# A four-layer decoder on eight cores: GpSimd's second chunk of window sums moved by two steps, and the second tile's first norm begun at another group

## The chip, the cores and the metric
One Trainium2 chip, all eight NeuronCores, one launch. The metric is device time in microseconds of the slowest core. Cores 0 to 3 take the first sequence of 8192 tokens, cores 4 to 7 the second; each core owns 2048 tokens and computes up to 168 tokens ahead of them again, so that no core waits for another.

## The reference, cut to what matters
The model has width 1024 and four layers. Layers 0 and 1 mix tokens by pooling, layers 2 and 3 by attention over a window of 128 tokens; each layer ends in a gated MLP with a causal convolution of width 3. All matmuls of the kernel are in bf16.

```python
def pool_mixer(h, w, scale):
    c = jnp.cumsum(h.astype(jnp.float32), axis=1)
    for gi, win in enumerate((2, 4, 8, 16)):      # 256 channels each
        cg = c[..., gi * GC:(gi + 1) * GC]
        lag = jnp.pad(cg, ((0, 0), (win, 0), (0, 0)))[:, :S]
        pooled.append((cg - lag) / cnt)
    pooled = stack(pooled) - h
    return einsum('bsgc,gcd->bsgd', pooled, w) * scale

def conv_ffn(h, w_up, conv_w, conv_b, w_down):
    u = h @ w_up                                  # 1024 -> 2 x 2816
    u = sum(conv_w[k] * up[:, k:k + S] for k in range(3)) + conv_b
    gate, val = split(u, 2)
    return (silu(gate) * val) @ w_down            # 2816 -> 1024

for l in range(4):
    x = x + mixer_l(rmsnorm(x, norm1_g[l]))
    x = x + conv_ffn(rmsnorm(x, norm2_g[l]), ...)
```

## The kernel before, in words
The residual stream x stays in SBUF, channels on partitions, tokens along the free dimension. Each layer is cut into three tiles of about 700 tokens, so there are twelve tiles, t = 0 to 11; tiles 0 to 5 are pooling layers. A tile is two stages.

The **up stage** has 22 groups, j = 0 to 21. In each TensorE multiplies the normed tile h by one 128-wide piece of w_up for the gate and one for the value (line 756, 32 matmuls). ScalarE takes both out of PSUM with the first convolution tap (line 1089), VectorE adds the other two taps (lines 1457 and 1459), ScalarE applies silu (line 1093), GpSimd multiplies gate and value into G (line 1779) and issues the next weight load.

The **down stage** has 16 groups of 22 matmuls: eight output pieces of 128 channels, each in two halves of the tokens. The first pair is line 779, the others line 766; VectorE adds each to x (line 1466). Weights lie in a ring of four slots wr, which w_up and w_down share. The first four pieces of w_down are loaded during the last groups of the up stage. A further load needs the slot of a piece whose two groups are done: GpSimd waits for the pair and issues (`load_w`, line 1563). So the fifth piece follows the first pair, the sixth the second pair, and the fifth is used by the ninth group, the sixth by the eleventh.

The next tile's mixer is woven into the down stage. Every engine runs the same generator of steps beside its part of the down groups, and a table, written by hand, says how many groups stand ahead of each step. Its first five rows are the ones in which the next tile is a pooling tile:

```python
GROUPS = [
    [0, 2, 1, 1, 1, 1, 1, 1, 1, 0, 2, 2, 1, 2],
    [0, 1, 2, 1, 1, 1, 1, 2, 1, 0, 1, 2, 1, 2],
    [2, 1, 1, 1, 1, 1, 1, 2, 0, 0, 1, 2, 1, 2],
    [2, 1, 1, 2, 1, 0, 2, 1, 0, 0, 1, 1, 2, 2],
    [0, 0, 2, 1, 1, 1, 1, 3, 0, 0, 2, 2, 1, 2],
```

The pooling mixer has steps 0 to 12. The channel groups are taken in the order window 2, 8, 16, 4 (`POOL_ORDER`), in steps 2, 4, 6 and 8 on TensorE (line 563, 8 matmuls each), so window 4 is the last. VectorE makes the sums of windows 2, 8 and 16 (lines 1255, 1265, 1268) and adds the results to x (line 1277). GpSimd makes the window of four tokens for its two chunks of 128 channels, `sums(2)` and `sums(3)`: one addition (line 1635), two more (1638), a scaling (1640) and the subtraction (1643), and in the first tile of a layer 16 columns more (1645). Steps 10 and 11 on TensorE are the sums of squares for the second norm (line 500), behind ScalarE's squares (line 869).

The next tile's first norm is woven into the up stage in the same way: `early_steps` says how many of its steps follow each group. ScalarE makes four blocks of squares (line 869); GpSimd adds them in four instructions a half (lines 1600, 1604, 1607, 1611); TensorE sums over the partitions (line 510); ScalarE takes the root (lines 873, 875); VectorE multiplies out 16 pieces (line 1157), with a copy of the last columns at the end (line 1190). For tiles 1 to 10 one step follows each group from the first on.

Engines work their instructions in program order. What is ahead in GpSimd's order holds up every load behind it.

Of the kernel before, what the change touches and what calls it, by code (L numbers as in the profile page):

```python
# [43 lines left out]
def tile_of(l, m):  # L44
    o0, e = FFN_TILES[l][m]
    ms = o0 - 2 if m == 0 else o0
    mid = (ms - (16 if m == 0 and l < N_A else 0) + e) // 4 * 2
    return o0, e, ms, mid
# [233 lines left out]

def early_steps(t, j):

    return 1 if t > 0 or 7 <= j < 13 else 0 if t == 0 and j < 7 else 2


def build_program():
# [20 lines left out]
    with ExitStack() as st:  # L309
# [554 lines left out]
        def _(e):  # L864
# [207 lines left out]
            def up(t, side):  # L1072
                l, m = TILES[t]
                o0, en, ms, mid = tile_of(l, m)
                W = en - o0
                nA = mid - o0 + 2
                off = 512 - nA
                cwb = l * 132
                for j in range(NFC):
                    us = []  # L1080
                    for gv in range(2):
                        i = (NFC * t + j) * 2 + gv
                        fc = gv * NFC + j
                        u = P.next()
                        us.append(u)
                        if i >= 5:
                            e.wait_ge(mul, (i - 5) // 2 + 1)
                        e.wait_ge(full[u.p], u.f0 + 1)
                        e.activation(out=F_of(i)[:, 0:W], in_=pair(u, off + 2, off + 2 + W), func=AF.Identity, bias=vcol("cb", l * 44 + fc),  # L1089
                                     scale=vcol("cw", cwb + 88 + fc)).then_inc(ev, 1)  # L1090
                    A = F_of((NFC * t + j) * 2)[:, 0:W]
                    e.wait_ge(free[us[0].p], us[0].rel)
                    e.activation(out=A, in_=A, func=AF.Silu).then_inc(sil, 1)  # L1093
                    for _ in range(early_steps(t, j)):
                        next(side, None)
# [441 lines left out]
        def _(e):  # L1537
# [27 lines left out]
            def load_s(u=None):  # L1565
                i = si.n
                if i >= len(splan):
                    return
                si.up()
                ap, n = splan[i]  # L1570
                if u is not None:
                    e.wait_ge(full[u.p], u.f0 + 1)
                e.dma_start(out=sw[i % 2][:, 0:n], in_=ap).then_inc(sfull[i % 2], 16)
# [51 lines left out]
            def pool(t):  # L1625
                l, m = TILES[t]
                o0, en, ms, mid = tile_of(l, m)
                T = 16 + en - ms
                z0 = 16 - ms

                def sums(c):

                    src = hn1[:, c, :]
                    s = psix[:, 16:T]
                    e.tensor_tensor(s, src[:, 16:T], src[:, 15:T - 1], ALU.add).then_inc(pst, 1)
                    for k in (2, 3):
                        e.wait_ge(pst, npt.up())
                        e.tensor_tensor(s, s, src[:, 16 - k:T - k], ALU.add).then_inc(pst, 1)  # L1638
                    e.wait_ge(pst, npt.up())
                    e.tensor_scalar(s, s, 0.25, None, ALU.mult).then_inc(pst, 1)  # L1640
                    e.wait_ge(pst, npt.up())
                    for a, b in [(16, T)] if m > 0 else [(16, z0), (z0 + 16, T)]:
                        z = e.tensor_tensor(src[:, a:b], psix[:, a:b], src[:, a:b], ALU.subtract)
                    if m == 0:
                        z = e.tensor_tensor(src[:, z0:z0 + 16], emean[:, c, :], h16[:, c, :], ALU.subtract)
                    z.then_inc(pdp, 1)
                    e.wait_ge(pdp, npd.up())

                if t > 0:
                    e.wait_ge(mul, NFC * t)  # L1650
                e.wait_ge(pds, 5 * t + 1)
                sums(2)
                yield
                sums(3)
                yield
                for g in range(4):
                    P.next()
                    u = P.next()
                    yield
                    yield  # L1660
                load_s(u)
                P.next(2)
                P.next(2)
                nsq.n += 4
                yield
                yield
                yield
# [78 lines left out]
            def sides(t):  # L1746
                for kind, a, b in side_stages(t):
                    if kind == "kv":
                        yield from kv(a)
                    elif kind == "final":  # L1750
                        yield from final(a)
                    elif kind == "pool":
                        yield from pool(t + 1)
                    else:
                        yield from attn(t + 1)
# [10 lines left out]
            for _ in pool(0):  # L1766
                pass
            for t in range(NT):
# [4 lines left out]
                for j in range(NFC):  # L1773
                    i = (NFC * t + j) * 2
# [20 lines left out]
                if t + 1 < NT:  # L1795
                    g = 0
# [63 lines left out]
```

## Time and profile before

| what | us |
|---|---|
| median of two runs | 2612.68 (2535.08 and 2690.29) |
| the profiled execution's own time | 2534.59 |
| span of its slowest core (core 2) | 2533.0 |
| spans of the other cores | 2519.7 to 2530.0 |
| TensorE busy on core 2 | 2381.6 (94%) |
| VectorE / ScalarE / GpSimd busy | 1836.3 / 1254.7 / 1211.9 |

The span runs from the first to the last instruction of a core, and the execution's own time holds 1.6 us more. The views of the trace are these. The head of the page gives span and busy times. The view of one line says what its engine waited for ahead of it. The timeline gives, in order of time, start, duration, engine, line, operation, tiles and count, and in brackets how long the engine stood idle ahead of it and who released it; neighbours of one kind are merged into one row. The view by stretches gives busy time and count for each engine and the granted TensorE clock as a share of its full 2.4 GHz.

### The profile page before, as it was taken

The numbers are of one execution on the slowest core, as the hardware profiler recorded it, in microseconds if no ns is written. First come the engines' busy times: TensorE is split into PE (matmuls) and PEld (weight loads), VectorE is DVE, ScalarE is ACT, GpSimd is POOL, SyncE is SP. The second block draws the span as 40 slices with busy tenths as digits, with TensorE's granted clock in tenths as the row PEclk, the third lists the DMA queues.
The fourth block names the chain that finished last, engine by engine and source line by source line (L and its number), as shares of the span: only waits on it lengthen the run. The fifth ranks groups of instructions, "written<-read, shape, count | busy, mean of one in ns | idle before, by whom it ended". The sixth has DMA issues, their size and how long they took to land.

```text
span 2533.0 us, 45885 instructions; the slowest of 8 cores (2519.7 to 2533.0 us)
## 1 busy us (share of the span) xinstructions
PE 2381.6 (94%) x16262; PEld 1499.6 (59%) x16262; DVE 1836.3 (72%) x2639; ACT 1254.7 (50%) x2050; POOL 1211.9 (48%) x988
## 2 busy tenths in 40 slices
PE   2998998999999999999899999999989999999998
PEld 1555665665665655665566566666656666665665
DVE  6785795786786884857685878678686866867773
ACT  1551551641633624646464655556465554656451
POOL 4354544544553662836283557435374443626340
PEclk9999999999999999999999999999999999999999
DMA  8456565564565646663367367546635654693583
GB/s 199 81 95 102 87 112 90 91 121 85 96 106 95 107 84 112 108 115 69 58 110 128 57 113 120 102 85 113 108 55 101 112 106 84 110 161 67 91 155 94
DMA packets 69503, 258.68 MB, mean 102 GB/s; under 512 B 7328, under 2 KB 16800, under 8 KB 66208
## 3 DMA queue, kind: packets, MB, share of 16 engines
q0 software_dynamic: 56736, 237.69, 55.1%
q1 hardware_dynamic: 12544, 18.04, 2.7%
q8 instruction: 136, 2.23, 0.4%
q14 instruction: 87, 0.71, 0.1%
HBM read 484.98 MB, written 8.39 MB: 195 GB/s over the span
## 4 chain that ended last, share of the span: by engine, by line
PE 69%; DVE 10%; ACT 8%; issue 5%; POOL 5%; DMA 2%; DVEq 0%; ACTq 0%; SPq 0%; POOLq 0%
PE ps L756 41%; PE ps L766 14%; PE ps L628 4%; PE ps L719 3%; PE ps L779 2%; DVE ft L1457 2%; ACT ft L1089 2%; POOL ft L1638 2%; DVE ft L1459 2%; DMA wr<-w_down 2%; ACT ft L1009 1%; PE ps L500 1%; DVE ft L1386 1%; POOL ft L1640 1%; PE ps L656 1%
## 5 line engine op out<-in xcount | busy, mean ns | idle before, releaser
L756 PE MATMUL ps<-h,wr 128*128 128x342 bf16 (+6 forms) x8448 | 1287.5, 313 | 15.8 <-DVE ft L1459 12.2
L756 PEld LDWEIGHTS ps<-h,wr 128*128 128x128 bf16 x8448 | 821.4, 98 | 476.9 <-issue 40.0
L1779 POOL TENSOR_TENSOR G<-ft 128x732 bf16<-128x732 f32 (+5 forms) x264 | 445.7, 1688 | 585.9 <-DVE ft L1459 502.7
L1089 ACT ACTIVATE ft<-ps,vecs_sb 128x732 f32<-128x732 f32 (+5 forms) x528 | 490.8, 937 | 474.2 <-PE ps L756 467.2
L1457 DVE SCALAR_TENSOR_TENSOR ft<-ps,vecs_sb,ft 128x732 f32<-128x732 f32 (+5 forms) x528 | 501.7, 950 | 173.0 <-ACT ft L1089 169.5
L766 PE MATMUL ps<-G,wr 128*128 128x366 bf16 (+9 forms) x3520 | 560.0, 317 | 26.5 <-DMA wr<-w_down 17.7
L1459 DVE SCALAR_TENSOR_TENSOR ft<-ps,vecs_sb,ft 128x732 f32<-128x732 f32 (+5 forms) x528 | 503.2, 953 | 56.1 <-DVE ft L1457 1.4
L766 PEld LDWEIGHTS ps<-G,wr 128*128 128x128 bf16 x3520 | 338.9, 99 | 238.4 <-issue 60.3
L1563 POOL DMA_DIRECT2D wr<-w_up x264 | 154.2, 584 | 249.0 <-PE ps L766 237.2
L1466 DVE TENSOR_TENSOR x_sb<-ps,x_sb 128x366 f32<-128x366 f32 (+6 forms) x192 | 98.5, 520 | 220.2 <-PE ps L766 161.2
L1093 ACT ACTIVATE ft<-ft 128x732 f32<-128x732 f32 (+5 forms) x264 | 208.2, 789 | 89.2 <-DVE ft L1459 87.2
L869 ACT ACTIVATE ft<-x_sb 128x1464 bf16<-128x1464 f32 (+9 forms) x38 | 48.0, 1321 | 289.0 <-DVE x_sb L1277 251.1
L1708 POOL TENSOR_TENSOR ft<-ft,rden 128x1024 bf16<-128x1024 bf16 (+2 forms) x48 | 102.1, 2128 | 145.0 <-DVE rden L1378 144.1
L1009 ACT ACTIVATE ft<-ps,nmax 128x129 bf16<-128x129 f32 (+2 forms) x384 | 122.3, 381 | 49.1 <-DVE nmax L1367 49.0
L1359 DVE COPY_PREDICATED ps<-masks_sb,ps 128x512 f32<-128x512 uint16 (+2 forms) x136 | 88.9, 691 | 75.6 <-PE ps L656 74.0
L869 ACT ACTIVATE U<-x_sb 128x1464 bf16<-128x1464 f32 (+10 forms) x72 | 98.8, 1374 | 61.0 <-DVE x_sb L1329 43.8
L1157 DVE SCALAR_TENSOR_TENSOR h<-x_sb,vecs_sb,ps 128x366 bf16<-128x366 f32 (+7 forms) x192 | 97.1, 575 | 40.5 <-ACT ps L875 40.5
L719 PE MATMUL ps<-h,sw 128*128 128x384 bf16 (+3 forms) x768 | 119.0, 310 | 6.6 <-ACT ft L1009 6.3
L628 PE MATMUL ps<-U,sw 128*128 128x384 bf16 (+3 forms) x768 | 114.9, 308 | 0.6 <-DVE mark L1428 0.6
L1367 DVE TENSOR_REDUCE nmax<-ps 128x4 f32<-128x516 f32 (+2 forms) x136 | 94.6, 695 | 14.8 <-DVE ps L1365 0.9
L719 PEld LDWEIGHTS ps<-h,sw 128*128 128x128 bf16 x768 | 72.6, 98 | 53.3 <-issue 20.7
L1695 POOL TENSOR_TENSOR ft<-ft,masks_sb 128x1024 bf16<-128x1024 bf16 x46 | 97.8, 2125 | 13.1 <-ACT ft L990 12.7
(101 smaller groups left out, 1938.9 us busy)
## 6 DMA issues: line engine op xcount, KB each, us to landing
wr<-w_up POOLq DMA_DIRECT2D x264, 512.0 KB, 5.8
wr<-w_down POOLq DMA_DIRECT2D x92, 704.0 KB, 8.1
sw<-w_q POOLq DMA_DIRECT2D x12, 1024.0 KB, 9.5
sw<-w_o POOLq DMA_DIRECT2D x12, 1024.0 KB, 9.9
x_sb<-xT SPq DMA_DIRECT2D x2, 2928.0 KB, 12.7
sw<-w_pool POOLq DMA_DIRECT2D x6, 512.0 KB, 9.1
x_sb<-xT SPq DMA_DIRECT2D x4, 752.0 KB, 11.5
yT<-x_sb SPq DMA_DIRECT2D x16, 170.0 KB, 5.0
```

What stands on the lines that cost most here:

```text
L628: z = e.matmul(pair(u, col, col + n), lhsT=wv[:, k, cl * 128:(cl + 1) * 128], rhs=hna[:, k, ac + o:ac + o + n], start=k == 0, stop=k == 7)
L719: z = e.matmul(pair(u, 0, b - a), lhsT=wv[:, c, dl * 128:(dl + 1) * 128], rhs=h[:, c, a - ms:b - ms], start=c == 0, stop=c == 7)
L756: z = e.matmul(pair(u, col, col + n), lhsT=uw[:, k, gv, :], rhs=h[:, k, a:a + n], start=k == 0, stop=k == 7)
L766: z = e.matmul(bank(u, 0, n), lhsT=dw[:, f, :], rhs=G[:, f, a - o0:b - o0], start=f == 0, stop=f == NFC - 1)
L869: e.activation(out=buf[:, 0:4 * n].rearrange("p (c t) -> p c t", c=4), in_=x_sb[:, cs:cs + 4, t0 + HX:t0 + HX + n], func=AF.Square).then_i ...
L1009: z = e.activation(out=ebuf[n_ % 3][0:nq, i, 0:129], in_=heads(u, nq)[:, k, 0:129], func=AF.Exp, bias=nmax[0:nq, n_ % 2, i:i + 1], accum_o ...
L1089: e.activation(out=F_of(i)[:, 0:W], in_=pair(u, off + 2, off + 2 + W), func=AF.Identity, bias=vcol("cb", l * 44 + fc), scale=vcol("cw", cw ...
L1093: e.activation(out=A, in_=A, func=AF.Silu).then_inc(sil, 1)
L1457: e.scalar_tensor_tensor(A, pair(u, off + 1, off + 1 + W), vcol("cw", cwb + 44 + fc), A, ALU.mult, ALU.add).then_inc(cv1, 1)
L1459: e.scalar_tensor_tensor(A, pair(u, off, off + W), vcol("cw", cwb + fc), A, ALU.mult, ALU.add).then_inc(free[u.p], 1)
L1563: e.dma_start(out=wr[i % NSLOT][:, 0:n], in_=ap).then_inc(wfull[i % NSLOT], 16)
L1779: e.tensor_tensor(G[:, j, 0:W], F_of(i)[:, 0:W], F_of(i + 1)[:, 0:W], ALU.mult).then_inc(mul, 1)
```

## The change
Two edits. In the pooling generator of GpSimd, `sums(3)` moves from step 1 to step 3; step 1 is now empty. In `early_steps` the first tile's up stage now takes no step behind groups 0 to 3, one behind groups 4 to 16 and two behind groups 17 to 21; before it was none behind 0 to 6, one behind 7 to 12 and two behind 13 to 21. The other tiles keep one a group.

```diff
 def early_steps(t, j):
 
-    return 1 if t > 0 or 7 <= j < 13 else 0 if t == 0 and j < 7 else 2
+    return 1 if t > 0 or 4 <= j < 17 else 0 if j < 4 else 2
...
                 sums(2)
                 yield
-                sums(3)
-                yield
-                for g in range(4):
+                yield
+                for i in range(4):
                     P.next()
                     u = P.next()
                     yield
+                    if i == 0:
+                        sums(3)
                     yield
                 load_s(u)
```

GpSimd's order at the start of tile 0's down stage, before; wr2, wr3, wr0 and wr1 are the slots, and the first load is the fifth piece of w_down:

```order
L1643 TENSOR_TENSOR U<-ft,U 128x732
L1635 TENSOR_TENSOR ft<-U 128x732
L1638 TENSOR_TENSOR ft<-ft,U 128x732 x2
L1640 TENSOR_SCALAR ft<-ft 128x732
L1643 TENSOR_TENSOR U<-ft,U 128x732
L1563 DMA wr2<-w_down 128x2816
L1563 DMA wr3<-w_down 128x2816
```

And now:

```order
L1643 TENSOR_TENSOR U<-ft,U 128x732
L1563 DMA wr2<-w_down 128x2816
L1635 TENSOR_TENSOR ft<-U 128x732
L1638 TENSOR_TENSOR ft<-ft,U 128x732 x2
L1640 TENSOR_SCALAR ft<-ft 128x732
L1643 TENSOR_TENSOR U<-ft,U 128x732
L1563 DMA wr3<-w_down 128x2816
```

The second chunk (lines 1635 to 1643) stands behind the load of the fifth piece, and still ahead of the sixth. The orders of tiles 1 and 4 change in the same way.

GpSimd's order at the same place of tile 3, before; here the fifth piece goes into wr0 and the sixth into wr1:

```order
L1643 TENSOR_TENSOR U<-ft,U 128x732
L1563 DMA wr0<-w_down 128x2816
L1635 TENSOR_TENSOR ft<-U 128x732
L1638 TENSOR_TENSOR ft<-ft,U 128x732 x2
L1640 TENSOR_SCALAR ft<-ft 128x732
L1643 TENSOR_TENSOR U<-ft,U 128x732
L1563 DMA wr1<-w_down 128x2816
```

And now:

```order
L1643 TENSOR_TENSOR U<-ft,U 128x732
L1563 DMA wr0<-w_down 128x2816
L1563 DMA wr1<-w_down 128x2816
L1635 TENSOR_TENSOR ft<-U 128x732
L1638 TENSOR_TENSOR ft<-ft,U 128x732 x2
L1640 TENSOR_SCALAR ft<-ft 128x732
L1643 TENSOR_TENSOR U<-ft,U 128x732
```

The chunk stands behind two loads, the fifth and the sixth piece. Tile 2 changes in the same way.

ScalarE's order in tile 0's up stage, before, from the last block of squares (line 869) to the root (873, 875); two rows of lines 1089 and 1093 are a group:

```order
L869 ACTIVATE U<-x_sb 128x1464
L1089 ACTIVATE ft<-ps,vecs_sb 128x734 x2
L1093 ACTIVATE ft<-ft 128x734
L1089 ACTIVATE ft<-ps,vecs_sb 128x734 x2
L1093 ACTIVATE ft<-ft 128x734
L873 ACTIVATE ps<-ps,epsc 128x732
L875 ACTIVATE ps<-ps 128x732
```

And now:

```order
L869 ACTIVATE U<-x_sb 128x1464
L1089 ACTIVATE ft<-ps,vecs_sb 128x734 x2
L1093 ACTIVATE ft<-ft 128x734
L1089 ACTIVATE ft<-ps,vecs_sb 128x734 x2
L1093 ACTIVATE ft<-ft 128x734
L1089 ACTIVATE ft<-ps,vecs_sb 128x734 x2
L1093 ACTIVATE ft<-ft 128x734
L873 ACTIVATE ps<-ps,epsc 128x732
L875 ACTIVATE ps<-ps 128x732
```

Between the last squares and the root, where GpSimd's additions and TensorE's sum (line 510) belong, three groups lie now instead of two. On TensorE line 510 stands behind groups 9 and 12 now, where it stood behind 12 and 14.

## Rows read from the trace of the kernel before

**Rows 1.** The head of the page.

```profile
span 2533.0 us, 45885 instructions; the slowest of 8 cores (2519.7 to 2533.0 us)
...
PE 2381.6 (94%) x16262; PEld 1499.6 (59%) x16262; DVE 1836.3 (72%) x2639; ACT 1254.7 (50%) x2050; POOL 1211.9 (48%) x988
```

**Rows 2.** The view of line 766: what TensorE waited for ahead of it (us, times).

```profile
  DMA wr<-w_down: 17.7, 4
```

**Rows 3.** Timeline of TensorE, down stage of tile 0: start, us, engine, line.

```profile
199.31 3.50 PE L766 MATMUL ps<-G,wr 128*128 128x358 bf16 x22 [0.62 <-DVE x_sb L1466]
...
221.14 3.67 PE L766 MATMUL ps<-G,wr 128*128 128x376 bf16 x22
231.18 5.32 PE L766 MATMUL ps<-G,wr 128*128 128x358 bf16 x22 [6.38 <-DMA wr<-w_down]
236.34 1.41 PE L563 MATMUL ps<-U,sw 128*128 128x366 bf16 x8
237.58 7.00 PE L766 MATMUL ps<-G,wr 128*128 128x376 bf16 x44
```

**Rows 4.** Busy us (count): PE, PEld, DVE, ACT, POOL; PEclk, DMA share, GB/s.

```profile
150.00:160.00 10.00, 6.94 (x35) 3.85 (x36) 4.75 (x8) 5.22 (x6) 4.96 (x5) 0.83 0.59 93
170.00:180.00 10.00, 9.68 (x63) 5.81 (x62) 9.58 (x13) 5.26 (x6) 3.62 (x5) 1.00 0.49 86
231.00:237.00 6.00, 5.82 (x27) 3.25 (x28) 0.39 (x1) 0.00 (x0) 0.00 (x0) 0.67 1.04 150
290.00:310.00 20.00, 20.00 (x131) 12.57 (x130) 16.10 (x18) 11.87 (x14) 16.89 (x15) 1.00 0.66 110
```

**Rows 5.** Timeline of GpSimd, down stage of tile 0.

```profile
208.19 1.58 POOL L1643 TENSOR_TENSOR U<-ft,U 128x732 bf16<-128x732 f32 x1
209.91 2.63 POOL L1635 TENSOR_TENSOR ft<-U 128x732 f32<-128x732 bf16 x1
...
222.01 1.68 POOL L1563 DMA_DIRECT2D wr<-w_down  x3 [0.60 <-POOL U L1643]
```

**Rows 6.** Timeline of TensorE, down stages of tiles 1, 2, 3 and 4.

```profile
413.97 9.56 PE L766 MATMUL ps<-G,wr 128*128 128x366 bf16 x44 [5.92 <-DMA wr<-w_down]
...
590.72 6.51 PE L766 MATMUL ps<-G,wr 128*128 128x366 bf16 x22 [3.83 <-DVE x_sb L1466]
...
780.45 5.08 PE L766 MATMUL ps<-G,wr 128*128 128x348 bf16 x22 [2.23 <-DMA wr<-w_down]
...
954.20 5.25 PE L766 MATMUL ps<-G,wr 128*128 128x366 bf16 x22 [3.19 <-DMA wr<-w_down]
```

**Rows 7.** Timeline of TensorE, up stage of tile 0.

```profile
153.06 0.47 PE L510 MATMUL ps<-G,ones_sb 128*128 128x366 bf16 x1 [3.46 <-POOL G L1611]
```

**Rows 8.** w_down issues at 222.0, 222.6, 582.0, 595.0: count, KB, median us to landing.

```profile
wr<-w_down POOLq DMA_DIRECT2D x1, 704.0 KB, 8.9
...
wr<-w_down POOLq DMA_DIRECT2D x2, 704.0 KB, 11.4
...
wr<-w_down POOLq DMA_DIRECT2D x1, 704.0 KB, 6.6
...
wr<-w_down POOLq DMA_DIRECT2D x1, 704.0 KB, 8.1
```

**Rows 9.** Timeline of GpSimd, down stages of tiles 1, 3 and 4.

```profile
405.33 1.68 POOL L1563 DMA_DIRECT2D wr<-w_down  x3 [0.60 <-POOL U L1643]
...
758.10 0.61 POOL L1563 DMA_DIRECT2D wr<-w_down  x1 [0.60 <-POOL U L1643]
...
772.00 1.67 POOL L1563 DMA_DIRECT2D wr<-w_down  x3 [2.02 <-issue]
...
946.32 1.67 POOL L1563 DMA_DIRECT2D wr<-w_down  x3 [0.60 <-POOL U L1643]
```

**Rows 10.** Waits of TensorE, up stage of tile 1 (us, times, longest).

```profile
PE ps L756 <- DVE ft L1459: 0.5, 2, 0.3
```

**Rows 11.** Timeline of SyncE at the start.

```profile
39.47 13.73 SPq L1830 DMA_DIRECT2D x_sb<-xT  x2
```

## The prediction
> **What bounds the kernel now.** I read the head of the page first: the slowest core spans 2533.0 us, all eight lie between 2519.7 and 2533.0, and TensorE is busy 2381.6 us of it, 94% [rows 1]. So only what makes TensorE wait, or run at a lower clock, can be worth anything; what an engine beside it does for longer or shorter is free until it is late for TensorE. Then I read line 766, the second layer's matmuls (G times w_down): its idle time has a releaser that is a transfer, w_down, four times and 17.7 us together [rows 2]. Then the timeline of TensorE, for where these four are, and the timeline of GpSimd at the same places, for why the transfer is late.
>
> Down stage of tile 0: after the first eight of its sixteen groups (22 matmuls each) TensorE ends at 224.81, stands for 6.38 us until a w_down slot has landed, and starts at 231.18 [rows 3]. The same 22 matmuls that take 3.50 us at 199.31 take 5.32 us behind the stall. The reader is to see the cause of that in the granted clock: 0.67 from 231 to 237, between the levels of 1.2 and 2.4 GHz, behind a stretch of standing [rows 4]. GpSimd's timeline tells why w_down came late [rows 5]: it ends the first chunk of four-token sums at 208.19 + 1.58 = 209.77, begins the second at once, ends it at 221.41, and only then, at 222.01, issues three w_down loads in a row. The slot had been free since the first pair of groups ended, at 199.31 - 0.62 = 198.7 [rows 3]. The load is late because its issue stands behind 11.5 us of arithmetic that TensorE needs only in its last pooling step, at 236.34.
>
> The same stall stands in tiles 1, 3 and 4, at 413.97, 780.45 and 954.20: 5.92, 2.23 and 3.19 us. Tile 2 has one at 590.72 of 3.83 us, but VectorE releases it, not a transfer [rows 6]. In the up stage of tile 0, TensorE waits 3.46 us at 153.06 for a sum of squares from GpSimd, line 1611 [rows 7].
>
> **Part 1: the second chunk of sums, two steps later.** It removes nothing and adds nothing; the same five instructions of 11.5 us stand behind one w_down issue that they stood ahead of (tiles 0, 1 and 4: the first load of the stage; tiles 2 and 3, where that one was already between the chunks: the second). What waits in the new order is cheap: each load waits for a pair of groups that ended long before, as 198.7 against 210.
>
> Tile 0. The load of the fifth w_down is issued at 209.77 + 0.60 (the pause that stands ahead of the issue at 222.01) = 210.4. How long it takes in this place the old kernel shows in tile 2, where a single load is issued between the chunks at 581.99: 6.6 us to landing, against 8.9 for the first of the train at 222.0 [rows 8]. So it lands by 210.4 + 6.6 = 217.0, at the latest 219.3, and TensorE asks for it at 224.81. The stall of 6.38 us goes, and with it the slow 22 matmuls, 5.32 - 3.50 = 1.82: together 8.2 us.
> What is late next? The sixth w_down. Its issue now stands behind the sums: 210.4 + 0.6 (issue) + 11.5 + 0.6 = 223.1, 1.1 us later than the whole train left before. As first of a shorter train it takes 8.1 us (the one at 595.0, tile 2) to 8.9, and lands at 231.2 to 232.0. TensorE gets there after groups 9 and 10 and a pooling step: 224.8 + 3.5 + 1.2 (236.34 to 237.58) + 3.5 = 233.0. It fits by 1.0 to 1.8 us. The pooling step between wants the sums at 228.3; they end at 222.5.
>
> Tile 1. The train leaves at 405.33 [rows 9], so the first chunk ended 12.1 us earlier, at 393.2; issue at 393.8, landed by 400.4 to 402.7, wanted at 413.97 - 5.92 = 408.05 [rows 6]. Gain 5.92, and 9.56 us for 44 matmuls against 2 x 3.50 in tile 0: 2.56; together 8.5 us. The sixth leaves at 406.5 and lands by 414.6 to 415.4; wanted at 408.05 + 7.0 + 1.2 = 416.3. It fits by 0.9 to 1.7.
>
> Tile 3. Here the fifth was issued at 758.10 already, and the stall at 780.45 is for the sixth, which left at 772.00 behind the second chunk [rows 6, 9]. Now it leaves right behind the fifth, at 758.7. Even as second of a train (rows 8 give 11.4 as the middle of two, so 13.9 for the second beside 8.9 for the first) it lands by 772.6, wanted at 778.2. Gain 2.23 + (5.08 - 3.40) = 3.9, with 3.40 for 22 matmuls of 348 columns, scaled from 3.50 and 358.
> Tile 4. The train left at 946.32 [rows 9]; the fifth now leaves one chunk and pause earlier, at 934.2, and lands by 943.1 against 954.20 - 3.19 = 951.0 wanted. Gain 3.19 + (5.25 - 3.50) = 4.9. The sixth leaves at 947.4, lands by 956.3; wanted behind two groups and a pooling step, at 951.0 + 8.2 = 959.2.
> Tile 2. No transfer is waited for, and VectorE's lateness at 590.72 has nothing to do with an issue: 0. From below, the chunk starts one issue later and could hold VectorE longer: -1; from above, the stall goes altogether: 3.83 + 3.01 (6.51 - 3.50). I take 0, by the row, whose releaser is VectorE.
> Sum of part 1: 8.2 + 8.5 + 0 + 3.9 + 4.9 = 25.5 us.
>
> A rule speaks against the margins. Rows first: between the chunks of sums, beside VectorE's own sums, the issue at 758.1 took 0.61 us and the load at 582.0 landed in 6.6 [rows 8, 9]. The Trainium skill, SBUF — State Buffer, section "SBUF: two separate sides", says that a transfer issued from GpSimd cannot get its descriptors written while VectorE holds the port that the two share. By that rule the fifth load could slide by one VectorE instruction, which changes nothing, and so could the sixth, whose margin is 1.0 us: that is rival A below.
>
> **Part 2: early steps of tile 0 from group 4, one a group up to 16.** The instructions stay the same: four squares, eight GpSimd additions, two sums on TensorE, one root, 16 norm products. What moves is the distance between them. Before, GpSimd's last addition and TensorE's second sum stood one group apart, because groups from 13 on took two steps; now they stand two groups apart, as in every later tile, where no such wait appears: in the whole up stage of tile 1 TensorE's only waits are 0.5 us for VectorE [rows 10]. Squares at group 4 need the second piece of x: the two loads' row on SyncE ends at 39.47 + 13.73 = 53.2, the second of them waits for the first to land [rows 11], and group 4 is at about 96.
> The price of the stall: from 150 to 160 TensorE starts 35 matmuls, where tile 1 does 131 in 20 us from 290 to 310; 65.5 - 35 = 30.5 missing, at 0.153 us each 4.7 us (the clock was 0.83 there) [rows 4]. What is late next is VectorE: it is busy 9.58 of 10 us from 170 to 180 [rows 4], and three products a group now come in three groups (17 to 19) instead of four, with one product and the copy left for group 20. At 0.58 us a product beyond TensorE's pace the backlog is smaller than before, so of the late waits I give back 0.5. Bounds: 2 us (VectorE takes most of it) and 6.6 us (the 4.7 and all that groups 14 to 21 take over tile 1's pace). I take 5.2, near the row of the stall.
>
> **Sum.** 25.5 + 5.2 = 30.7 us. Against the profiled execution's own time, 2534.59 us, of which 1.6 lie around the span: 2503.9 us. The median shown, 2612.68, is the mean of 2535.08 and 2690.29; the profiled execution stands with the lower one, and so does my number. As all cores have the same order, the slowest gains what core 2 gains; the quickest, 2519.7, is still ahead of it.
>
> **The rivals.**
> A. The wait moves to the sixth w_down (tiles 0 and 1, margins of 1 us). For it: it leaves 1.1 us later than before, and TensorE comes 8 us earlier. Against: three first-of-train landings of 8.1 to 8.9. If it lands like the second of a train, 13.9 us after 223.1 = 237.0 against 233.0, the stall is 4.0 and the slow matmuls 1.8, in tile 1 the same: 11.6 us lost, gain 19, 2515.5 us.
> B. The start gives nothing, since VectorE fills what the stall leaves: for it the 9.58 of 10; against it, that the work is spread over more groups. 30.7 - 4.5 = 26.2, 2508.4 us.
> C. Slower: GpSimd's second chunk takes the place of the load. TensorE's last pooling step waits for it in five tiles. Place: 228.3 in tile 0, where it ends at 222.5, so 5.8 to spare; 415.0 against 405.9 in tile 1, 9.1. With some 7 to spare in each, it decides once the chunk takes over 18.5 us instead of 11.5, and it costs more than the 30.7 beyond 18.5 + 6.1 = 24.6. At 28 us it would be 5 x 9.5 - 30.7 = 17 us slower, 2551 us. Against: VectorE's work beside it is the same as at 209.91, where it took 11.5.
> D. The order does more than I count (tile 2's stall goes too, the later w_up loads leave earlier): 2496.
>
> **How the numbers follow.** Forecast 0.62, A 0.20, B 0.11, C 0.02, D 0.05. The range takes in A and D with their spread and the bounds of part 2, and leaves a part of A's worst and C out: 2492 to 2521. About 2% is what a measurement of this kernel can tell from no change, here 50 us. Only a doubled D would pass it below (0.03), only C above (0.02); the rest, 0.95, lies within.
>
> **What would show it.** In the changed profile line 766 has no wait for w_down in the down stages of tiles 0 to 4, and the 17.7 us are gone; GpSimd's w_down issue stands between lines 1643 and 1635; landing of that one 6.6 to 8.9 us; no wait of TensorE's line 563 for GpSimd; the stall of 3.8 us in tile 2 stays; line 510 has no wait for line 1611. Wrong: a wait for w_down two groups later (A), line 563 waiting for line 1643 (C), waits for line 1459 at groups 18 to 21 of over 3 us (B).

## The result, and the profile after

Some executions of every kernel here are slowed on one die by a lower granted clock, and all times and ratios below leave them out. The changed kernel takes 2507.3 to 2512.1 us, with a mean of 2509.2, and the kernel before 2532.1 to 2536.8 us on the same chip, with a mean of 2534.3. The ratio is 0.9901, with a 95% interval of 0.9888 to 0.9914: a gain of 1.0% that is clear of the noise, though under the 2% from which a change is called faster here. The profiled execution of the changed kernel took 2509.77 us. The prediction was 2503.9, in a range of 2492 to 2521.

The head of the page of the changed kernel:

```profile
span 2508.2 us, 45881 instructions; the slowest of 8 cores (2496.1 to 2508.2 us)
...
PE 2367.8 (94%) x16258; PEld 1494.5 (60%) x16262; DVE 1836.0 (73%) x2639; ACT 1254.6 (50%) x2050; POOL 1211.3 (48%) x988
```

The span and mean granted clock of three of its cores:

```profile
core 0: 2508.2 us, clock 0.994
core 2: 2500.8 us, clock 0.994
core 7: 2496.1 us, clock 0.995
```

The cores lay 13.3 us apart before [rows 1]; now they lie 12.1 apart. Core 2 went from 2533.0 to 2500.8, which is 32.2 us. But the slowest core is another one now, core 0, and from slowest to slowest it is only 24.8 us. Where that difference of 7 us comes from is most of what follows.

First, line 766 on the slowest core, the view of [rows 2]:

```profile
  issue: 37.0, 89
  DVE x_sb L1466: 10.5, 8
```

The releaser w_down, 17.7 us in four waits, is gone (these two lines are all the waits that it lists). TensorE's timeline in the down stage of tile 0, changed kernel, the view of [rows 3] (start, length, engine, line, operation; in brackets the wait ahead of it). The edit moved the lines at the end of the source by one, so the multiplication that was line 1779 is line 1780 here:

```profile
194.81 0.47 PE L779 MATMUL ps<-G,wr 128*128 128x358 bf16 x2 [1.10 <-POOL G L1780]
...
216.62 1.68 PE L563 MATMUL ps<-U,sw 128*128 128x366 bf16 x8 [1.04 <-DVE U L1268]
218.13 7.00 PE L766 MATMUL ps<-G,wr 128*128 128x376 bf16 x44
224.97 1.41 PE L563 MATMUL ps<-U,sw 128*128 128x366 bf16 x8
226.22 7.00 PE L766 MATMUL ps<-G,wr 128*128 128x376 bf16 x44
```

GpSimd's timeline there, the view of [rows 5]:

```profile
205.19 1.58 POOL L1643 TENSOR_TENSOR U<-ft,U 128x732 bf16<-128x732 f32 x1
207.37 0.61 POOL L1563 DMA_DIRECT2D wr<-w_down  x1 [0.60 <-POOL U L1643]
208.00 1.53 POOL L1635 TENSOR_TENSOR ft<-U 128x732 f32<-128x732 bf16 x1
...
216.82 1.58 POOL L1643 TENSOR_TENSOR U<-ft,U 128x732 bf16<-128x732 f32 x1
219.00 1.14 POOL L1563 DMA_DIRECT2D wr<-w_down  x2 [0.60 <-POOL U L1643]
```

The fifth w_down is issued at 207.37, between the chunks. The eighth and ninth group now stand in one row of 44 matmuls at 218.13, with 7.00 us; before, the ninth waited 6.38 us and took 5.32. The second chunk ends at 218.40; the last pooling step at 224.97 does not wait for it. The sixth w_down leaves at 219.00. The changed kernel's DMA issues, the view of [rows 8], in three short stretches that hold the fifth (207.37), the sixth (219.0) and one of tile 2 (562.0); the last column is us from issue to landing:

```profile
wr<-w_down POOLq DMA_DIRECT2D x1, 704.0 KB, 7.3
...
wr<-w_down POOLq DMA_DIRECT2D x1, 704.0 KB, 8.6
...
wr<-w_down POOLq DMA_DIRECT2D x1, 704.0 KB, 9.1
```

So the sixth lands at 227.6, and is wanted at 226.22 + 3.5 = 229.7, when the second half of the last row above begins. TensorE's timeline of the changed kernel in tiles 1 to 4, beside [rows 6]:

```profile
393.13 10.41 PE L766 MATMUL ps<-G,wr 128*128 128x366 bf16 x66
...
571.28 5.25 PE L766 MATMUL ps<-G,wr 128*128 128x366 bf16 x22 [4.36 <-DVE x_sb L1466]
...
756.83 3.41 PE L766 MATMUL ps<-G,wr 128*128 128x348 bf16 x22
...
916.05 0.78 PE L563 MATMUL ps<-U,sw 128*128 128x366 bf16 x4 [0.20 <-DVE U L1268]
...
917.72 10.40 PE L766 MATMUL ps<-G,wr 128*128 128x366 bf16 x66
```

The stalls of 5.92, 2.23 and 3.19 us are gone, and the matmuls that stood behind them run through. The one at 571.28 that VectorE releases has stayed, 4.36 us now. In the up stage of tile 0 the second sum over the partitions no longer waits (there is no bracket, against 3.46 us in [rows 7]), and the granted clock stays at 1.00 where it was 0.83 [rows 4]. TensorE's timeline of the changed kernel:

```profile
140.75 0.32 PE L510 MATMUL ps<-G,ones_sb 128*128 128x366 bf16 x1
140.90 7.64 PE L756 MATMUL ps<-h,wr 128*128 128x360 bf16 x48
```

Its busy time by stretch, with the columns of [rows 4]:

```profile
140.00:160.00 20.00, 19.60 (x126) 11.95 (x125) 16.16 (x20) 14.21 (x16) 8.44 (x8) 1.00 0.54 99
```

In the stages behind tile 4 no instruction was moved, and yet their times changed. TensorE's timeline through the last up stage into the last down stage, slowest core of the changed kernel:

```profile
2368.11 37.29 PE L756 MATMUL ps<-h,wr 128*128 128x342 bf16 x256 [2.71 <-DMA wr<-w_up]
2406.98 28.01 PE L756 MATMUL ps<-h,wr 128*128 128x342 bf16 x192 [1.58 <-DMA wr<-w_up]
2439.75 5.48 PE L779 MATMUL ps<-G,wr 128*128 128x512 bf16 x19 [4.76 <-DMA wr<-w_down]
```

The same place (the first matmuls of the last down stage) on the slowest core of the kernel before:

```profile
2464.29 5.92 PE L779 MATMUL ps<-G,wr 128*128 128x512 bf16 x20 [3.35 <-DMA wr<-w_down]
```

On this core only w_down was waited for before, 3.35 us; now core 0 waits for w_up too, 2.71 and 1.58 us, and 4.76 for w_down. By stages, from the first matmul of a stage to the first of the next, the account of the slowest cores (core 2 before, core 0 after) is, in us:

| stage | before | after | difference | forecast |
|---|---|---|---|---|
| up, tile 0 | 123.5 | 118.5 | -5.0 | -5.2 |
| down, tile 0 | 72.5 | 65.8 | -6.7 | -8.2 |
| down, tile 1 | 72.7 | 64.1 | -8.6 | -8.5 |
| down, tile 2 | 70.2 | 69.5 | -0.7 | 0 |
| down, tile 3 | 66.4 | 61.8 | -4.6 | -3.9 |
| down, tile 4 | 71.1 | 65.1 | -6.0 | -4.9 |
| up, tile 11 | 105.8 | 111.8 | +6.0 | 0 |

The up stages of tiles 1 to 4 are the same within 0.01 us, and the stages of tiles 5 to 10 are 0.8 longer in sum. For the stages up to the end of tile 4 the forecast was 30.7 us and 31.7 came; 6.8 were lost behind.

### The profile page after: what moved, and what is told of

Read it like the earlier page. It is cut to its first block, busy times and chain, and to the rows that moved or that the text cites. A ratio compares the mean times of both kernels' runs of the same rounds, so it can differ in the third digit from the quotient of the medians.

```text
span 2508.2 us, 45881 instructions; the slowest of 8 cores (2496.1 to 2508.2 us)
## 1 busy us (share of the span) xinstructions
PE 2367.8 (94%) x16258; PEld 1494.5 (60%) x16262; DVE 1836.0 (73%) x2639; ACT 1254.6 (50%) x2050; POOL 1211.3 (48%) x988
## 3 DMA queue, kind: packets, MB, share of 16 engines
q8 instruction: 136, 2.23, 0.3%
## 4 chain that ended last, share of the span: by engine, by line
PE 68%; DVE 12%; ACT 9%; issue 6%; DMA 3%; POOL 1%; DVEq 0%; ACTq 0%; SPq 0%; POOLq 0%
PE ps L756 40%; PE ps L766 15%; PE ps L628 4%; PE ps L719 3%; DVE ft L1457 2%; PE ps L779 2%; ACT ft L1089 2%; DVE ft L1459 2%; ACT ft L1009 2%; DVE U L1265 1%; PE ps L500 1%; DMA sw<-w_q 1%; PE ps L656 1%; DVE U L1268 1%; ACT U L1009 1%
## 5 line engine op out<-in xcount | busy, mean ns | idle before, releaser
L766 PE MATMUL ps<-G,wr 128*128 128x366 bf16 (+9 forms) x3518 | 547.1, 313 | 9.1 <-DVE x_sb L1466 8.8
L1359 DVE COPY_PREDICATED ps<-masks_sb,ps 128x512 f32<-128x512 uint16 (+2 forms) x136 | 88.8, 691 | 74.3 <-PE ps L656 72.5
L719 PEld LDWEIGHTS ps<-h,sw 128*128 128x128 bf16 x768 | 72.7, 98 | 53.5 <-issue 21.0
## 6 DMA issues: line engine op xcount, KB each, us to landing
sw<-w_o POOLq DMA_DIRECT2D x12, 1024.0 KB, 11.5
x_sb<-xT SPq DMA_DIRECT2D x2, 2928.0 KB, 12.8
```

The costliest lines, as they stand in the source:

```text
L719: z = e.matmul(pair(u, 0, b - a), lhsT=wv[:, c, dl * 128:(dl + 1) * 128], rhs=h[:, c, a - ms:b - ms], start=c == 0, stop=c == 7)
L766: z = e.matmul(bank(u, 0, n), lhsT=dw[:, f, :], rhs=G[:, f, a - o0:b - o0], start=f == 0, stop=f == NFC - 1)
```

## The experiments

**Each part alone.** The first run keeps the early steps as before, the second keeps the sums.

```diff
 # e1_sums: the changed kernel, but
-    return 1 if t > 0 or 4 <= j < 17 else 0 if j < 4 else 2
+    return 1 if t > 0 or 7 <= j < 13 else 0 if t == 0 and j < 7 else 2
```

> Part 1 alone: the second chunk of sums at step 3, tile 0's early steps as before. My theory (the waits for w_down are made by GpSimd's order, and the cores then run in step and lose some time to each other in the last up stage): the w_down waits of tiles 0, 1, 3 and 4 are gone, tile 0's down stage is shorter by 8 us, tile 1's by 8.6, tile 3's by 4.6, tile 4's by 6; the up stage of tile 0 keeps its 123.5 us; the last tile's up stage takes 107 to 111 us on the slowest cores instead of 106; the time is 2510 to 2514 us, 21 to 25 below before. Rival (the late loss comes from the early steps, or is a thing of its own): the last up stage stays at 106 to 107 on all cores, and the time is 2507 to 2509.

```diff
 # e2_steps: the kernel before, but
-    return 1 if t > 0 or 7 <= j < 13 else 0 if t == 0 and j < 7 else 2
+    return 1 if t > 0 or 4 <= j < 17 else 0 if j < 4 else 2
```

> Part 2 alone: early steps of tile 0 from group 4, the sums at step 1. My theory: the up stage of tile 0 takes 118 us instead of 123.5 on all cores, the w_down waits of tiles 0, 1, 3 and 4 stay (11 to 18 us a core), so that the cores still lie some 10 us apart within a pair; the last up stage stays at 106 to 107 us on every core, and the time is 2528 to 2531 us. Rival (the early steps bring the late loss): the last up stage takes 108 to 112 on some cores and the time is 2532 to 2535.

Measured, as a ratio to the kernel before with its 95% interval: e1_sums 0.9924 [0.9907, 0.9942], at 2514.6 to 2516.0 us; e2_steps 0.9984 [0.9972, 0.9996], at 2526.6 to 2532.2. Their product is 0.9908, and both parts together gave 0.9901 [0.9888, 0.9914]. TensorE's timeline of e1_sums still has the stall of the up stage:

```profile
152.30 0.47 PE L510 MATMUL ps<-G,ones_sb 128*128 128x366 bf16 x1 [3.46 <-POOL G L1611]
```

What line 766 waits for in e2_steps still has its w_down, with the time and the number of waits:

```profile
  DMA wr<-w_down: 17.7, 4
```

The down stages of e1_sums are 64.1 us in tile 0 (1.7 shorter than with both parts), 64.1 in tile 1, 61.8 in tile 3 and 65.0 in tile 4. Its last up stage takes 111.9 us on core 0 and 110.9 on core 5, against a highest of 107.2 before. So part 1 takes the waits away and the late loss comes with it. Its rival (late stage at 106 to 107, time 2507 to 2509) is wrong; my own theory had 107 to 111 and 2510 to 2514, and both came 1 us higher. e2_steps is less clean: I had expected 106 to 107 us for its last up stage on every core, and two cores took 108.2 and 108.4, which is where its rival put some of them. Its mean of 106.9, against 106.5 before and 108.4 in e1_sums, and its median time of 2530.8 us, below the rival's 2532 to 2535, say that the early steps bring little of the loss.

**The cores of a pair, in step or apart.** All eight cores run the same program, but before they did not run it alike. What line 766 waited for in the kernel before, on core 0:

```profile
  DMA wr<-w_down: 18.1, 4
```

And on core 1:

```profile
  DMA wr<-w_down: 10.7, 4
```

The cores 0 and 1, 2 and 3, and so on are called pairs here. The first matmul of tile 5's up stage tells how far two neighbours have come. Its start counts from the core's own first instruction; that all cores begin at the same moment is taken for granted and not shown. Of the six rows that follow only the starts are read: a row is cut where the stretch asked for ends, so its length and count can be a part. TensorE's timeline of the kernel before, core 0:

```profile
985.36 9.95 PE L756 MATMUL ps<-h,wr 128*128 128x368 bf16 x63
```

Core 1 of the same kernel:

```profile
972.59 12.59 PE L756 MATMUL ps<-h,wr 128*128 128x368 bf16 x80
```

The changed kernel, core 0:

```profile
955.63 6.54 PE L756 MATMUL ps<-h,wr 128*128 128x368 bf16 x41
```

The changed kernel, core 1:

```profile
955.01 7.16 PE L756 MATMUL ps<-h,wr 128*128 128x368 bf16 x45
```

The kernel e7_offset (below), core 0:

```profile
965.89 9.33 PE L756 MATMUL ps<-h,wr 128*128 128x368 bf16 x59
```

And its core 1:

```profile
971.75 12.59 PE L756 MATMUL ps<-h,wr 128*128 128x368 bf16 x80
```

The two are 12.8 us apart before, 0.6 after, and 5.9 in e7_offset. My new theory was that cores in step ask for their loads at one time and get them later. Two tests: bring back an offset, and take bytes away.

```diff
 # e7_offset: the changed kernel, but (t is the number of the next tile)
                 sums(2)
                 yield
+                if t in (1, 2):
+                    sums(3)
                 yield
...
-                    if i == 0:
+                    if i == 0 and t not in (1, 2):
                         sums(3)
```

> The changed kernel, with the second chunk back at step 1 in the down stages of tiles 0 and 1 only. It brings back two waits for w_down, in which the two cores of a pair (0 and 1, 2 and 3, and so on) lose unlike times. My theory (the late loss is made by the two cores of a pair running in step): from the first up stage to the end of tile 4 the cores take 897 to 903 us instead of 887, some 5 us apart in each pair, and the rest up to the last down stage takes 1476 to 1478.5 us in the mean of the cores, nearer to the 1476.1 of the kernel before than to the 1479.9 of the changed kernel; the time is 2519 to 2523 us. Rival (the late part is slower for another reason, such as the time at which it begins): the mean of the rest stays at 1479 to 1481 and the time is 2522 to 2527.

```diff
 # e4_quarter: the changed kernel, but
-                        e.dma_start(out=w[:, 0:SLOT], in_=dr["w_down"][l, NSLOT + q]).then_inc(lfull[q], 16)
+                        e.dma_start(out=w[:, 0:SLOT // 4], in_=dr["w_down"][l, NSLOT + q][:, 0:SLOT // 4]).then_inc(lfull[q], 16)
```

> The changed kernel, in which the four additional pieces of w_down that are loaded in the last tile's up stage are loaded by a quarter only; their matmuls use what lies in the rest of the buffers. My theory (the loss in the last up stage is the transfers' own rate, with all cores at it at once): the waits for w_up and w_down in the last up stage are gone, the stage takes 106 us or less on all cores, the spans of the cores lie within 4 us, and the time is 2500 to 2505 us. Rival (it is GpSimd's order or VectorE that is late there): the stage keeps 107 to 112 us.

Measured: e7_offset 0.9958 [0.9942, 0.9974], 2521.7 us in the median; e4_quarter 0.9895 [0.9879, 0.9910], 2507.7 us. The table has all kernels of this study, from the profiled execution of each, the eight cores' timelines read as above: how far the four pairs are apart at tile 5; the early part (first up matmul to tile 5's up stage); the rest, up to the last down stage; and the last up stage in it. Mean and highest of eight cores, in us.

| kernel | pairs apart | early, mean / highest | rest, mean / highest | last up, mean / highest |
|---|---|---|---|---|
| before | 9.9 to 13.7 | 912.7 / 918.8 | 1476.2 / 1478.7 | 106.5 / 107.2 |
| e2_steps | 10.3 to 13.1 | 908.8 / 914.8 | 1476.3 / 1477.5 | 106.9 / 108.4 |
| e7_offset | 5.9 to 9.0 | 901.7 / 906.3 | 1477.0 / 1478.4 | 106.6 / 107.2 |
| after | 0.6 to 1.6 | 886.8 / 887.4 | 1479.9 / 1484.1 | 108.6 / 111.8 |
| e1_sums | 0.4 to 1.5 | 892.0 / 892.5 | 1480.7 / 1485.9 | 108.4 / 111.9 |
| e3_from0 | 0.3 to 1.1 | 886.2 / 886.9 | 1479.5 / 1482.3 | 108.2 / 109.7 |
| e10_early | 0.2 to 1.6 | 886.8 / 887.5 | 1479.9 / 1484.0 | 108.4 / 112.7 |
| e4_quarter | 0.5 to 1.9 | 886.8 / 887.4 | 1478.7 / 1481.9 | 106.6 / 107.2 |
| e9_short | 1.0 to 2.2 | 882.2 / 882.9 | 1479.2 / 1483.6 | 107.7 / 110.8 |
| e11_all | 1.1 to 2.4 | 882.9 / 884.2 | 1479.0 / 1482.4 | 107.9 / 110.7 |
| e5_spread | 0.8 to 2.5 | 887.0 / 887.4 | 1481.9 / 1486.2 | 111.1 / 113.2 |
| e8_best | 1.0 to 2.6 | 884.3 / 884.7 | 1482.6 / 1485.8 | 111.1 / 114.2 |

The three kernels whose pairs are 6 us or more apart need 1476.2 to 1477.0 for the rest, the nine in step 1478.7 to 1482.6. Each row comes from one profiled execution, but the others agree: the mean of the eight spans is 2525.4 us over 28 executions of the kernel before and 2503.2 over 7 of the changed one, 22.2 apart, where the early part alone gained 25.9. Some 3.7 us are lost behind there too. The loads point the same way, by little. From issue to landing, in the mean of all weight loads of the eight cores that are issued between tile 5's up stage and the last up stage, they take 6.83, 6.89 and 6.85 us in before, e2_steps and e7_offset, and 6.90 to 7.19 in the nine in step; the w_up loads of the last up stage take 6.70 before and 6.99 after.

e7_offset, which is the changed kernel with two stalls put back, falls to the first group, as the theory said (1476 to 1478.5) and against the rival (1479 to 1481); its early part was forecast at 897 to 903 on the cores and came at up to 906.3. Two things it leaves open. All eight cores come into step in the changed kernel, so it does not tell whether the other core of the pair matters or any of the seven. And it also begins the rest 15 us later; that a late start alone would do it is not ruled out, though e1_sums starts 5 us later than the changed kernel and gains nothing (1480.7).

e4_quarter says which loads are slow in the last up stage: with three quarters of four of them left out, the stage is at 106.6 again in the mean and 107.2 at most, and its waits for w_up are gone. Not all of the forecast came. The stage was to take 106 us or less on all cores (105.3 to 107.2 came), the spans were to lie within 4 us (7.1), and the time is 2507.7 and not 2500 to 2505. The other late stages, which hold none of these loads, kept their loss (1478.7 - 106.6 = 1372.1 us for the rest without the last up stage, against 1371.3 in the changed kernel and 1369.7 before), and the wait for w_down at the stage's end stayed at 4.68 us, as TensorE's timeline of e4_quarter shows:

```profile
2436.88 8.32 PE L779 MATMUL ps<-G,wr 128*128 128x512 bf16 x30 [4.68 <-DMA wr<-w_down]
```

The Trainium skill, HBM Reference, section "Specifications (TRN2)", says that the two cores of a domain share its bandwidth. The runs fit with this: the loss goes away when the cores are apart (1476.2 to 1477.0 us), and in the last up stage when they ask for less (106.6 us). That it is the memory of a pair, and not another thing that the cores share, no run here separates.

**Where the additional loads stand.** The four loads of the last up stage follow groups 3, 7, 11 and 15. They were moved later and earlier:

```diff
 # e5_spread: the changed kernel, but (e10_early: (0, 4, 8, 12) and j // 4)
-                    if t == NT - 1 and j in (3, 7, 11, 15):
-                        q = (j - 3) // 4
+                    if t == NT - 1 and j in (6, 10, 14, 18):
+                        q = (j - 6) // 4
```

> The changed kernel, with the four additional loads of w_down in the last up stage issued behind groups 6, 10, 14 and 18 instead of 3, 7, 11 and 15. The quarter-size run showed that their transfers make the loss in this stage. My theory (the rate over the whole stage is what lacks, and a start three groups later only pushes the loads into the last w_down loads): the last up stage stays at 107 to 112 us and the time within 2 us of the changed kernel. Rival (the first one meets a leftover of the stage before, and later is better): the stage takes 106 to 107 us and the time is 2505 to 2507.

> The changed kernel, with the four additional loads of the last up stage behind groups 0, 4, 8 and 12 instead of 3, 7, 11 and 15. The run with 6, 10, 14, 18 lengthened the stage to 111.1 us in the mean of the cores (108.5 in the changed kernel), and the run with a quarter of the bytes shortened it to 106.6. My theory (the stage lacks transfer rate where these loads meet the last four of w_down, issued from group 18 on): the mean of the stage is 106.5 to 108 us, and the time 2506 to 2509 us. Rival (place does not matter, only bytes): 108 to 109 and the time as in the changed kernel, 2507 to 2512.

Measured: e5_spread 0.9914 [0.9896, 0.9932], 2511.4 us, the stage at 111.1 in the mean; e10_early 0.9899 [0.9883, 0.9916], 2507.7 us, the stage at 108.4. Both times lie within the noise of the changed kernel, so it is the stage that decides. Later is worse there, 2.5 us in the mean: within the 107 to 112 that I had expected of e5_spread, but for the highest core (113.2), and against its rival. Earlier is no better, within 0.2 us of the changed kernel, where I had expected 106.5 to 108; there the rival holds. Moved later, the loads run into the last w_down loads, and the wait for these grows, here in TensorE's timeline of e5_spread, core 6:

```profile
2441.22 11.75 PE L779 MATMUL ps<-G,wr 128*128 128x512 bf16 x43 [8.22 <-DMA wr<-w_down]
```

**What is left in tile 0.** The changed kernel shows two small waits that were not there before: 1.10 us for GpSimd at 194.81 and 1.04 for VectorE at 216.62. One step behind every group, from the first:

```diff
 # e3_from0: the changed kernel, but
-    return 1 if t > 0 or 4 <= j < 17 else 0 if j < 4 else 2
+    return 1
```

> The changed kernel with one early step behind every group from the first, as the other tiles have it. My theory (what is left in tile 0 is VectorE's backlog from three norm products a group in groups 17 to 19): TensorE's wait for line 1780 at the start of the down stage (1.1 us) goes, VectorE's products are done by group 19, the up stage of tile 0 takes 117 to 118 us and the down stage 64.5 instead of 65.8; the time is 1 to 3 us below the changed kernel. Rival (the backlog is harmless, the waits come from GpSimd's own lateness): the same 65.8 and the same time within 1 us.

Measured: 0.9892 [0.9870, 0.9913], two runs at 2506.8 and 2507.2 us, an interval that overlaps the changed kernel's. The up stage takes 117.7 to 118.9 us (forecast 117 to 118), which is no gain, the down stage 64.1 instead of 65.8, and the wait for line 1780 is gone. VectorE ends the last product and the copy behind it 4.6 us before the down stage begins (180.9 and 185.5), in the changed kernel 1.3 us after (188.3 and 187.0), so the 1.7 us are its backlog from three norm products a group, as forecast. About half of it is lost again in tile 2, whose down stage takes 70.3 us in the mean instead of 69.4: the early part of the table is only 0.6 us shorter.

**The stall of tile 2.** VectorE is late there. GpSimd's second chunk was left out in this one stage, but for 16 columns, and what follows computes with the values that stand there:

```diff
 # e9_short: the changed kernel, but in GpSimd's sums
+                    if t == 3 and c == 3:
+                        e.tensor_tensor(src[:, z0:z0 + 16], emean[:, c, :], h16[:, c, :], ALU.subtract).then_inc(pdp, 1)
+                        e.wait_ge(pdp, npd.up())
+                        return
```

> The changed kernel, in which GpSimd leaves out the second chunk of four-token sums in the down stage of tile 2 alone, but for one short instruction; what follows uses the values that stand there. My theory (VectorE is late for the seventh group's PSUM bank in tile 2 because its own sums are held up by GpSimd's): VectorE's second scan (3.17 us at 562.95) and its 1.42 us instruction at 568.12 fall to some 1.7 and 0.2, the stall of 4.4 us falls to 1 to 2, and the down stage takes 64 to 67 us instead of 69.5. Rival (VectorE has that much work by itself): the stage keeps 68.5 to 70.

The scan at 562.95 is the third of the stage, not the second. VectorE's timeline from the third scan of this stage on, changed kernel:

```profile
562.95 3.17 DVE L1265 TENSOR_TENSOR_SCAN U<-U 128x734 f32<-128x734 bf16 x1
566.23 1.96 DVE L1268 SCALAR_TENSOR_TENSOR U<-U 128x134 bf16<-128x134 f32 x2
568.12 1.42 DVE L1270 TENSOR_TENSOR U<-U,h 128x16 bf16<-128x16 f32 x1
```

GpSimd's two additions beside it:

```profile
564.72 4.79 POOL L1638 TENSOR_TENSOR ft<-ft,U 128x718 f32<-128x718 f32 x2
```

VectorE again, in e9_short:

```profile
562.43 1.68 DVE L1265 TENSOR_TENSOR_SCAN U<-U 128x734 f32<-128x734 bf16 x1
564.21 0.96 DVE L1268 SCALAR_TENSOR_TENSOR U<-U 128x134 bf16<-128x134 f32 x2
565.09 0.17 DVE L1270 TENSOR_TENSOR U<-U,h 128x16 bf16<-128x16 f32 x1
```

And TensorE's timeline of e9_short behind its wait for VectorE:

```profile
567.00 3.58 PE L766 MATMUL ps<-G,wr 128*128 128x366 bf16 x22 [0.60 <-DVE x_sb L1466]
```

The same three rows take 3.17, 1.96 and 1.42 us beside GpSimd's sums and 1.68, 0.96 and 0.17 without them. The stall falls from 4.36 to 0.60 us, below the 1 to 2 expected, and the stage, 69.1 to 69.5 us in the changed kernel, takes 64.1 on every core. The run was made once, at 2505.0 us, so only its trace is read. So the term that I had set to 0 is GpSimd's doing: not the order of its loads, but its arithmetic beside VectorE's. The Trainium skill, SBUF — State Buffer, section "SBUF: two separate sides", says of the port that the two engines share that one of them waits for the other's whole instruction. These rows agree: 16 columns take 1.25 us longer, and end at 568.12 + 1.42 = 569.54, with GpSimd's additions (564.72 + 4.79 = 569.51).

**Later still, and all together.** e8_best had steps from group 0, the second chunk at step 5 in all tiles and the loads of e5_spread. e11_all has steps from group 0, the chunk at step 5 in tile 2 only, and the loads of e10_early.

```diff
 # e11_all: the changed kernel, with early steps and loads as above, and
-                    if i == 0:
+                    if i == (1 if t == 3 else 0):   # e8_best: if i == 1:
                         sums(3)
```

> Early steps of tile 0 one behind every group from the first, the second chunk of sums at step 5 instead of 3, and the four additional loads of the last up stage behind groups 6, 10, 14 and 18. My theory: the sixth w_down is issued ahead of the sums in tiles 0 to 4, its margin of 1 us becomes 10, which changes no time as nothing waited for it; the down stage of tile 0 takes 64.1 us, the others as in the changed kernel; TensorE's last pooling step does not wait for GpSimd's chunk; the time is 2505 to 2509 us. Rival (the margin at the last pooling step is gone, the chunk ends some 11 us later than at step 3): TensorE's line 563 waits 1 to 5 us for line 1643 in some of the five stages and the time is 2510 to 2525.

> The additional loads as in the run before, tile 0's early steps one behind every group, and the second chunk of sums at step 5 in the down stage of tile 2 alone, at step 3 elsewhere. My theory (each does here what it did apart): tile 0's down stage 64.1 us as in the run with steps from group 0, tile 2's 66.4 as in the run with step 5, so that the cores take 883 to 884 us up to the end of tile 4 instead of 887; the last up stage 106.5 to 108; the time 2502 to 2506 us, the best so far. Rival (what is gained early is lost again late, as the cores run in step): 2507 to 2511 us.

Measured: e8_best 0.9917 [0.9897, 0.9936], 2509.2 us in the median; e11_all 0.9884 [0.9864, 0.9904], 2503.9 us. In e8_best line 563 waits for VectorE only, up to 1.1 us, never for line 1643, so its rival is wrong; but "the others as in the changed kernel" is wrong too: tile 2 takes 66.4 us on seven of the eight cores instead of 69.5, tiles 0, 1 and 3 some 0.5 more than 64.1, 64.1 and 61.8. Its time is just above the 2505 to 2509 expected, with a last up stage of 111.1 us as in e5_spread. In tile 2 the step at which the chunk starts decides how much of VectorE's late sums it meets, and the stall is shorter, in TensorE's timeline of e8_best, core 3:

```profile
567.15 3.58 PE L766 MATMUL ps<-G,wr 128*128 128x366 bf16 x22 [2.79 <-DVE x_sb L1466]
```

e11_all keeps that (66.4 to 67.9 us in tile 2) without the rest. It is the lowest of the kernels that compute the whole result, with a ratio 0.0017 (some 4 us) below the changed kernel's, but the intervals of the two overlap. Its last up stage came at 107.9 in the mean, and it met its expectation of 2502 to 2506.

## Why the prediction held, and where it did not

**The waits for w_down, by GpSimd's order.** Right: the fifth load, now issued between the chunks, landed 7.3 us after its issue (6.6 to 8.9 forecast), and all four waits went, with the slow matmuls behind them. Tile 1 gave 8.6 against 8.5.

**Tile 0, 8.2 us.** It gave 6.7. The mechanism stands; what was missed is that part 2 leaves VectorE late at the end of the up stage, which the down stage pays: 1.7 us, as e1_sums and e3_from0 show with 64.1 for 65.8. In the sum I had it the other way round ("of the late waits I give back 0.5").

**Tiles 3 and 4, 3.9 and 4.9 us.** They gave 4.6 and 6.0. What was left out of the sum are waits for VectorE. In tile 3 one of 0.38 us at 773.40 is gone. In tile 4 the step of line 563 waits 0.20 us for VectorE at 916.05, where it waited 1.19 before, in TensorE's timeline of the kernel before:

```profile
942.35 0.78 PE L563 MATMUL ps<-U,sw 128*128 128x366 bf16 x4 [1.19 <-DVE U L1268]
```

VectorE's last scan ahead of it took 2.94 us then and takes 1.94 now, as GpSimd's second chunk begins 1.1 us later beside it; that is a reading of the rows, and no run was made for it.

**Tile 2, 0.** It gave 0.7 on the slowest core, and in the mean of the cores it cost 0.2 (69.1 to 69.5 after, 68.2 to 70.2 before). The wait for VectorE had nothing to do with an issue, as I said; that GpSimd's chunk makes it was missed. Of the bound from above, 6.8 us, e9_short found 5.4.

**The sixth load (rival A).** It was wanted 2.1 us after it landed, just above my 1.0 to 1.8, as the chunk took 10.4 us and not 11.5. No core waited. (For tile 4 my terms give 934.2 + 0.6 + 11.5 + 0.6 = 946.9 for its issue and not 947.4, which changes nothing.)

**The start, 5.2 us.** The up stage of tile 0 became 5.0 us shorter, but 1.7 of them were paid back in the down stage. e2_steps, part 2 alone, gives 0.16% or 4 us of time, within its interval of 1 to 7, and 3.9 in the early part of the table (912.7 to 908.8). Beside part 1 it is worth 5.2 there (892.0 to 886.8), of which 0.9 come from tile 2, for which I had forecast nothing.

**The sum of the parts.** 30.7 forecast, 31.7 measured up to tile 5. That they come within 1 us is in part luck: 1.7 too little in tile 0 stand against 2.6 too much in tiles 1 to 4. The failed step stands behind the sum: "As all cores have the same order, the slowest gains what core 2 gains". It does so up to tile 5, where all cores now need 886.2 to 887.4 us. But waits of some 18 us on one core of a pair and 11 on the other, with the slow matmuls behind them, had set the two 10 to 14 us apart, and in the stages behind, that had been worth 3.7 us a core in the mean (1476.2 against 1479.9). The slowest core pays more: core 2 needed 1477.3 us for the rest before, core 0 needs 1484.1 now. So 31.7 became 24.8. The prediction has no term for the stages behind tile 4. The measured time lies next to rival B's 2508.4, but B's mechanism explains little of it: B had the start give nothing, and the up stage of tile 0 gained 5.0 of 5.2, with 1.7 back through VectorE.

## What to carry to other kernels

Where loads are issued from an engine that also computes, look at each issue's neighbours in program order: a load behind 11 us of arithmetic was up to 11 us late here, and the price is the wait and then the matmuls at a lower clock behind it. When a stall that differs between cores is removed, the cores can come into step, and later stages that load much can get slower; a gain read from one core is to be checked against the slowest core at the end. And work given to an engine with time to spare is not free when it slows the engine that is late, as GpSimd's chunk did with VectorE in tile 2.

## What the runs showed of the hardware

- Beside GpSimd's additions a scan of 734 columns on VectorE took 3.17 us instead of 1.68, a pair of short instructions on 718 columns 1.96 instead of 0.96, and one of 16 columns a channel 1.42 instead of 0.17.
- With no data exchanged between them, the cores were slower when they ran in step: the rest of the kernel took 1476.2 to 1477.0 us in the mean with pairs 6 to 14 us apart, and 1478.7 to 1482.6 with pairs in step.
- Behind a stall of 4.36 us 22 matmuls of 366 columns took 5.25 us, at a granted clock of 0.67. Behind one of 2.79 us they took 3.58, at 1.00, and behind 0.60 us 3.58 too. But behind the 2.23 us of tile 3 [rows 6] 22 matmuls of 348 columns took 5.08, at 0.67, so these rows give no length of a stall from which the clock falls.
